# Attention values that leave TensorE transposed, in a hybrid decoder layer on eight cores

### What does this kernel compute?

```python
h = rms_norm(x, pre_norm_g)
a_u, a_v, sq, sk, sv, mq, z = split(h @ w_in)
y_a = chunked_spatial_gating(gelu(a_u), gelu(a_v), ...)      # 512 wide
y_b = sliding_window_attention(sq, sk, sv, sinks, rel_bias)  # 4 heads x 64, 2 kv heads
y_c = memory_cross_attention(mq, mk, mv)                     # 4 heads x 64, 256 memory tokens
y = concat(y_a, y_b, y_c) * silu(z)
x = x + rms_norm(y @ w_out, post_norm_g)
# window: out = (p @ v) / (sum(p) + exp(sink));  memory: out = (p @ v) / sum(p)
```

### What was edited?

V is now the stationary operand and the weights E stream: the output has features on partitions and tokens on columns. Two heads go to the two halves of the output's partitions (columns of the array), as pairs of matmuls. The sum of the weights comes from a second set of matmuls whose stationary operand is a [128, 64] block of ones, so each sum stands on all 64 partitions of its head. The transposes of y and the column of ones in V are gone; the four mixed 64-wide pieces of z and the rows of w_out are permuted on the host to fit. Sums, reciprocals and products on VectorE are now 128 x 256 elements; `den`, `rden`, `rdm` and `ybc` have one buffer each in place of two. The DMA scratch is set to 8192 bytes (it was the default of 16384).

```diff
-    nc = bass.Bass("TRN2", target_bir_lowering=False)
+    nc = bass.Bass("TRN2", target_bir_lowering=False, dynamic_dma_scratch_size=8192)
...
-    Vaug = ring("Vaug", [P, 4, 2, VW], BF16, 3)
+    Vw = ring("Vw", [P, 4, P], BF16, 3)
+    ones = sb("ones", [P, 64], BF16)
...
         def window_values(n):
...
             q.wait_ge(v_E, 2 * n + 2)
             if n:
-                q.wait_ge(v_ctr, n)
+                q.wait_ge(v_pvs, n)
...
-            for kv in range(2):
-                ev = E[(n % 4) * 2 + kv][:].rearrange("p (j g c) -> p j g c", j=2, g=2)
-                for g in range(2):
-                    h = 2 * kv + g
-                    if n % 16:
-                        q.matmul(out=o[:, h, 0:65], lhsT=ev[:, 0, g, :], rhs=vprev[:, kv, 0:65], start=True, stop=False)
-                    r = q.matmul(out=o[:, h, 0:65], lhsT=ev[:, 1, g, :], rhs=vcur[:, kv, 0:65], start=(n % 16 == 0), stop=True)
+            for c0, sums in ((0, False), (256, True)):
+                o = [bk[B_S1][ps[kv], c0:c0 + 256] for kv in range(2)]
+                if n % 16:
+                    for kv in range(2):
+                        q.matmul(out=o[kv], lhsT=ones[:] if sums else vprev[:, ps[kv]], rhs=ev[kv][:, 0:256],
+                                 start=True, stop=False)
+                for kv in range(2):
+                    r = q.matmul(out=o[kv], lhsT=ones[:] if sums else vcur[:, ps[kv]], rhs=ev[kv][:, 256:512],
+                                 start=(n % 16 == 0), stop=True)
...
         def mem_values(n):
...
-            for h in range(4):
-                for mb in range(2):
-                    r = q.matmul(out=o[:, h, 0:65], lhsT=Em[s % 2][:, h, mb, t * P:(t + 1) * P],
-                                 rhs=mvaug[s // 4][:, mb, h, 0:65], start=(mb == 0), stop=(mb == 1))
+            for c0, sums in ((0, False), (256, True)):
+                for c in range(2):
+                    for mb in range(2):
+                        for hh in range(2):
+                            h = 2 * c + hh
+                            r = q.matmul(out=bk[B_S0][hh * 64:(hh + 1) * 64, c0 + c * P:c0 + (c + 1) * P],
+                                         lhsT=ones[:] if sums else mvv[s // 4][:, mb, h * 64:(h + 1) * 64],
+                                         rhs=Em[s % 2][:, h, mb, t * P:(t + 1) * P], start=(mb == 0), stop=(mb == 1))
             r.then_inc(p_pvm, 1)
-
-        def y_transposes(n):
...
         def window_out(n):
...
-            q.tensor_tensor(out=den[i][:], in0=o[:, :, 64], in1=esink[:], op=ALU.add).then_inc(v_den, 1)
+            q.tensor_tensor(out=den[:], in0=v[:, 1, :, :], in1=esink[:].unsqueeze(2).to_broadcast([P, 2, P]),
+                            op=ALU.add).then_inc(v_den, 1)
...
-            q.reciprocal(out=rden[i][:], in_=den[i][:]).then_inc(v_rden, 1)
+            q.reciprocal(out=rden[:], in_=den[:]).then_inc(v_rden, 1)
...
+            q.tensor_tensor(out=ybc[:, 0:2, :], in0=v[:, 0, :, :], in1=rden[:], op=ALU.mult).then_inc(v_pvs, 1)
...
         def mem_out(n):
...
-            q.reciprocal(out=rdm[i][:], in_=o[:, :, 64]).then_inc(v_rdm, 1)
+            q.reciprocal(out=rdm[:], in_=v[:, 1, :, :]).then_inc(v_rdm, 1)
...
+            q.tensor_tensor(out=ybc[:, 2:4, :], in0=v[:, 0, :, :], in1=rdm[:], op=ALU.mult).then_inc(v_pvm, 1)
...
         def y_out(n):
...
-            q.wait_ge(p_ctr, n + 1)
+            q.wait_ge(v_pvs, n + 1)
+            q.wait_ge(v_pvm, n + 1)
```

More of the change, by code:

```diff
@@ L16 @@
 EPS = 1e-6
-VW = 68
 C_U, C_Q, C_K, C_MQ, C_Z, C_V, C_SV = 0, 512, 768, 896, 1152, 2176, 2688
@@ L72, in build_program @@
     emask_d = din("emask", [P, 1024])
-    sinks_d = din("sinks", [P, 4])
+    sinks_d = din("sinks", [P, 2])
     ident_d = din("ident", [P, P])
@@ L96, in build_program @@
     EBT = sb("EBT", [P, 1024])
-    esink = sb("esink", [P, 4])
+    esink = sb("esink", [P, 2])
     mhalf = sb("mhalf", [P, 4])
@@ L120, in build_program @@
     Em = [sb("Em0", [P, 4, 2, 512], BF16), wmem_bf[:].rearrange("p (h m) c -> p h m c", h=4)]
[L121 to L124, removed]
+    den = sb("den", [P, 2, P])
+    rden = sb("rden", [P, 2, P])
+    rdm = sb("rdm", [P, 2, P])
+    ybc = sb("ybc", [P, 4, P], BF16)
     yT = ring("yT", [P, 8, P], BF16, 3)
@@ L128, in build_program @@
     mkT = ring("mkT", [P, 2, 256], BF16, 2)
-    mvaug = ring("mvaug", [P, 2, 4, VW], BF16, 2)
+    mvv = ring("mvv", [P, 2, 256], BF16, 2)
     ident_f = xd[0][:, 640:768]
@@ L157, in build_program @@
     p_tr, p_pj, p_mkv, p_lg = sem("p_tr"), sem("p_pj"), sem("p_mkv"), sem("p_lg")
-    p_sp, p_pvs, p_pvm, p_ctr, p_out, p_bias = sem("p_sp"), sem("p_pvs"), sem("p_pvm"), sem("p_ctr"), sem("p_out"), sem("p_bias")
+    p_sp, p_pvs, p_pvm, p_out, p_bias = sem("p_sp"), sem("p_pvs"), sem("p_pvm"), sem("p_out"), sem("p_bias")
     a_sq, a_pj, a_mk, a_lg, a_sq2, a_const = sem("a_sq"), sem("a_pj"), sem("a_mk"), sem("a_lg"), sem("a_sq2"), sem("a_const")
@@ L359, in window_values @@
             s, t = divmod(n, 4)
-            o = bk[B_S1][:, 0:4 * VW].rearrange("p (h w) -> p h w", h=4)
-            vprev = Vaug[s % 3][:, t - 1, :, :] if t else Vaug[(s - 1) % 3][:, 3, :, :]
-            vcur = Vaug[s % 3][:, t, :, :]
+            vprev = Vw[s % 3][:, t - 1, :] if t else Vw[(s - 1) % 3][:, 3, :]
+            vcur = Vw[s % 3][:, t, :]
             q.wait_ge(v_E, 2 * n + 2)
             if n:
-                q.wait_ge(v_ctr, n)
+                q.wait_ge(v_pvs, n)
             else:
@@ L368, in window_values @@
             q.wait_ge(a_pj, s * GPS + G_SV + 1)
-            for kv in range(2):
-                ev = E[(n % 4) * 2 + kv][:].rearrange("p (j g c) -> p j g c", j=2, g=2)
-                for g in range(2):
-                    h = 2 * kv + g
-                    if n % 16:
-                        q.matmul(out=o[:, h, 0:65], lhsT=ev[:, 0, g, :], rhs=vprev[:, kv, 0:65], start=True, stop=False)
-                    r = q.matmul(out=o[:, h, 0:65], lhsT=ev[:, 1, g, :], rhs=vcur[:, kv, 0:65], start=(n % 16 == 0), stop=True)
+            ps = [slice(kv * 64, (kv + 1) * 64) for kv in range(2)]
+            ev = [E[(n % 4) * 2 + kv] for kv in range(2)]
+            for c0, sums in ((0, False), (256, True)):
[7 more added lines that the diff above has]
+                                 start=(n % 16 == 0), stop=True)
             r.then_inc(p_pvs, 1)
@@ L379, in mem_values @@
             s, t = divmod(n, 4)
-            o = bk[B_S0][:, 0:4 * VW].rearrange("p (h w) -> p h w", h=4)
             q.wait_ge(a_lg, lg_mem(s, 7) + 1)
             q.wait_ge(v_sp, 4 * (n + 1))
-            for h in range(4):
-                for mb in range(2):
-                    r = q.matmul(out=o[:, h, 0:65], lhsT=Em[s % 2][:, h, mb, t * P:(t + 1) * P],
-                                 rhs=mvaug[s // 4][:, mb, h, 0:65], start=(mb == 0), stop=(mb == 1))
-            r.then_inc(p_pvm, 1)
-        def y_transposes(n):
[L390 to L395, removed]
+            for c0, sums in ((0, False), (256, True)):
[6 more added lines that the diff above has]
+                                         rhs=Em[s % 2][:, h, mb, t * P:(t + 1) * P], start=(mb == 0), stop=(mb == 1))
+            r.then_inc(p_pvm, 1)
         def out_project(n, half):
@@ L468, in tensor @@
                     mem_logits(s, 0)
-            if has_n:
-                y_transposes(n)
             if has_b:
@@ L530, in project @@
             elif j == G_SV:
-                if s == 0:
-                    q.wait_ge(g_ms, 1)
                 if s >= 3:
                     q.wait_ge(p_pvs, 4 * (s - 2) + 1)
-                q.activation(out=Vaug[s % 3][:, :, :, 0:64], in_=o.rearrange("p (t h d) -> p t h d", t=4, h=2),
-                             func=AF.Copy).then_inc(a_pj, 1)
+                q.activation(out=Vw[s % 3][:], in_=o.rearrange("p (t c) -> p t c", t=4), func=AF.Copy).then_inc(a_pj, 1)
             elif j == G_K:
@@ L657, in mem_v @@
                 q.wait_ge(p_mkv, 4 * b + 2 + m + 1)
[L658 to L661, removed]
+                q.tensor_copy(out=mvv[b][:, m, :], in_=bk[B_LG + m][:, 0:256]).then_inc(v_mv, 1)
         def stats(n):
@@ L717, in window_out @@
         def window_out(n):
-            i = n % 2
-            o = bk[B_S1][:, 0:4 * VW].rearrange("p (h w) -> p h w", h=4)
+            v = bk[B_S1][:].rearrange("p (w g c) -> p w g c", w=2, g=2)
             q.wait_ge(p_pvs, n + 1)
@@ L722, in window_out @@
                 q.wait_ge(a_const, 2)
-            q.tensor_tensor(out=den[i][:], in0=o[:, :, 64], in1=esink[:], op=ALU.add).then_inc(v_den, 1)
+            else:
+                q.wait_ge(v_rden, n)
+            q.tensor_tensor(out=den[:], in0=v[:, 1, :, :], in1=esink[:].unsqueeze(2).to_broadcast([P, 2, P]),
+                            op=ALU.add).then_inc(v_den, 1)
             q.wait_ge(v_den, n + 1)
-            q.reciprocal(out=rden[i][:], in_=den[i][:]).then_inc(v_rden, 1)
+            if n:
+                q.wait_ge(v_pvs, n)
```

(30 more changed lines are left out.)

### What did one profiled run look like?

The page is one execution under the profiler, slowest core; times in us unless marked ns, Lnnn a source line. Parts: engine busy times, 40 slices in busy tenths (PEclk is TensorE's granted clock), DMA queues, the critical chain, the costliest instruction groups (busy, mean ns, idle before and its releaser), DMA issues.

```text
span 652.0 us, 12164 instructions; the slowest of 8 cores (648.9 to 652.0 us)
## 1 busy us (share of the span) xinstructions
PE 524.8 (80%) x3365; PEld 260.0 (40%) x3428; DVE 368.3 (56%) x1010; ACT 338.7 (52%) x580; POOL 167.9 (26%) x284
## 2 busy tenths in 40 slices
PE   0637587898889888987899888988898889998663
PEld 0315343453445444443444444534444444543220
DVE  0413505557755665566755676576556655676442
ACT  2322336465666665656657465656666555675101
POOL 5302102213322330323232223133223302241211
PEclk9987879899999999999999999999999999999768
DMA  9999961012122222222222212211222111112221
GB/s 189 226 233 192 194 116 66 33 45 86 65 101 105 89 98 98 98 98 98 98 98 98 75 70 98 105 77 66 98 98 98 67 64 65 66 66 78 85 97 65
DMA packets 25556, 64.58 MB, mean 99 GB/s; under 512 B 3473, under 2 KB 11793, under 8 KB 25490
## 3 DMA queue, kind: packets, MB, share of 16 engines
q1 hardware_dynamic: 16130, 54.88, 23.3%
q0 software_dynamic: 9360, 8.91, 10.1%
HBM read 55.92 MB, written 16.78 MB: 111 GB/s over the span
## 4 chain that ended last, share of the span: by engine, by line
PE 51%; DVE 13%; ACT 13%; issue 12%; DMA 7%; POOL 3%; DVEq 1%; ACTq 1%; POOLq 0%
PE bk L252 21%; PE bk L409 12%; DMA sb_wmem_bf<-wmem 7%; PE bk L259 7%; DVE sb_hT L641 3%; ACT sb_junk L580 3%; ACT L514 3%; DVE sb_tO L759 2%; PE bk L268 2%; DVE sb_xs L635 2%; DVE sb_vhat L685 2%; PE bk L342 2%; ACT sb_xs L490 2%; PE bk L394 2%; ACT L529 1%
## 5 line engine op out<-in xcount | busy, mean ns | idle before, releaser
L252 PE MATMUL bk<-sb_hT,sb_win_bf 128*128 128x512 bf16 x1048 | 254.0, 383 | 8.9 <-ACT sb_sztmp L525 3.4
L252 PEld LDWEIGHTS bk<-sb_hT,sb_win_bf 128*128 128x128 bf16 x1088 | 99.8, 98 | 112.0 <-issue 15.7
L409 PE MATMUL bk<-sb_wout_bf,sb_yT 128*128 128x512 bf16 x494 | 126.6, 397 | 11.1 <-DVE sb_tO L759 6.1
L759 DVE TENSOR_TENSOR sb_tO<-bk,sb_gpost 128x512 f32<-128x512 f32 x64 | 44.1, 689 | 110.8 <-ACT sb_junk L580 110.8
L409 PEld LDWEIGHTS bk<-sb_wout_bf,sb_yT 128*128 128x128 bf16 x512 | 49.6, 101 | 73.7 <-issue 23.3
L580 ACT ACTIVATE sb_junk<-bk 128x512 bf16<-128x512 f32 x64 | 38.2, 598 | 64.8 <-PE bk L409 64.8
L890 POOL TENSOR_TENSOR sb_yT<-sb_tA,sb_gu 128x512 bf16<-128x512 f32 x32 | 51.2, 1600 | 55.5 <-DVE sb_tA L704 38.9
L259 PE MATMUL bk<-sb_win_bf,sb_hT 128*128 128x512 bf16 x251 | 61.4, 388 | 2.4 <-DMA sb_win_bf<-win 1.7
L490 ACT ACTIVATE sb_xs<-sb_xa 128x1024 bf16<-128x1024 f32 x35 | 36.9, 1055 | 25.2 <-DMA sb_xa<-mem 14.0
L898 POOL TENSOR_SCALAR sb_r<-sb_ss 128x1 f32<-128x1 f32 x32 | 10.8, 338 | 151.0 <-ACT sb_junk L580 151.0
L870 POOL TENSOR_SCALAR sb_rrA<-sb_ssA 128x1 f32<-128x1 f32 x36 | 6.9, 192 | 152.0 <-ACT sb_xs L490 150.4
(11 more groups left out here) (84 smaller groups left out, 657.6 us busy)
## 6 DMA issues: line engine op xcount, KB each, us to landing
sb_xd<-x SPq DMA_DIRECT2D x32, 512.0 KB, 3.3
out<-sb_xd SPq DMA_DIRECT2D x32, 512.0 KB, 2.6
sb_xa<-x SPq DMA_DIRECT2D x31, 512.0 KB, 4.5
sb_win_bf<-win POOLq DMA_DIRECT2D x4, 1024.0 KB, 56.1
sb_xa<-mem SPq DMA_DIRECT2D x4, 512.0 KB, 15.7
sb_wout_bf<-wout POOLq DMA_DIRECT2D x2, 1024.0 KB, 37.0
sb_win_bf<-win POOLq DMA_DIRECT2D x1, 1280.0 KB, 20.4
sb_wmem_bf<-wmem POOLq DMA_DIRECT2D x1, 1024.0 KB, 47.6
```

The source lines that it names most:

```text
L252: r = q.matmul(out=o[:], lhsT=win_bf[:, k, col:col + P], rhs=hT[s % 2][:, k, :], start=(k == 0), stop=(k == 7))
L409: r = q.matmul(out=bk[B_D][:], lhsT=yT[n % 3][:, k, :], rhs=wout_bf[:, k, half * 512:(half + 1) * 512], start=(k == 0), stop=(k == 7))
L759: q.tensor_tensor(out=tO[:, hs], in0=bk[B_D][:], in1=gpost[:, hs], op=ALU.mult).then_inc(v_o, 1)
```

### How fast was the old version?

| | before |
|---|---|
| time, median of 3 | 653.59 us (653.44 to 654.6) |
| the profiled execution's own time | 653.59 us |
| its span on the slowest core | 652.0 us |
| TensorE matmul busy | 524.8 us (80%) |
| TensorE weight load busy | 260.0 us (40%) |
| VectorE busy | 368.3 us (56%) |
| ScalarE busy | 338.7 us (52%) |
| GpSimd busy | 167.9 us (26%) |

### What did the forecast say?

TensorE was taken to set the step of about 17 us wherever VectorE doesn't hold it up. A loss of +1.5 us per four steps, over eight groups and less in the start, made about +11 us: 662 us, range 646 to 676.

### What happened to the run time?

Run time went up by 6.5%.

The changed kernel took 696.55 us (median of 4, 694.42 to 698.35) against 654.02 us for the kernel before; the ratio is 1.065, 95% interval 1.061 to 1.069. It is 6.5% slower. The profiled execution has a span of 696.3 us, 44.3 us more than before. On this chip some executions of any kernel run with one die's cores at a lower clock and some per cent longer; those are left out everywhere (one of the experiments had one of 723.83 us).

The account below looks back on a forecast made before the run.

Parts of the forecast that it names:

- the price of a reciprocal: On VectorE: 5 to 8 ns per element, so 1.4 to 2.2 us for 256 elements, about +1.5 us each.
- which one hurts: VectorE chain: first reciprocal hides in 2.14 us of idle before L759; second, ahead of stats, vhat, scaling and hT, is exposed.
- step 1: Spatial matmuls: stalls counted by length, about 1.5 us lost in each of two steps of four; no slower clock included.
- the step of the z gates: One step of four: loses the stop before the transposes of y without a new stall, so wins 1.7 us.
- step 2: TensorE's matmuls per step: 1,552 columns become 4,096, counting as 2,048 if pairs run side by side; +0.2 us.
- step 3: Whole kernel: +1.5 us per four steps over eight groups, about +11 us, less in the start; the end got no term.
- the two steps whose end is held: Two steps of four where VectorE's chain already held TensorE at the spatial matmuls, up to 1.45 us; each loses about 1.5 us.
- the start: The kernel's first part: the loss of about +11 us was to be less there, by no stated amount.
- The way to the other side: VectorE's reciprocal extra is fixed, not per element: two steps lose 0.3 us each, -1.1 us per four steps, 644 us; faster: 0.26.

### Why was the prediction wrong?

The direction was right (slower), the size was not: 662 us were forecast, in a range up to 676, and the kernel took 696.55 us, 6.5% more than before and not 1.2%.

Some words first. A step is the work on one tile of 128 tokens, a group is four steps, and a stall is time in which TensorE waits. Once in each step TensorE does the spatial matmuls, and before them it waits for hT, the scaled transposed x, which VectorE writes at the end of a long chain.

**The main cause.** The reciprocals on VectorE grew from 128 x 4 to 128 x 256 elements and from 178 ns to 1,753 ns each, and one of them, the memory attention's, stands in the chain of VectorE work that TensorE waits for before the spatial matmuls. With both reciprocals replaced by copies of the same size and all the rest of the change in place the kernel took 658.67 us: 37.9 of the 42.5 us go away. With the memory attention's alone replaced it took 667.20 us, with the window attention's alone 692.1 us. A good part of this loss reaches the time through TensorE's clock, which falls behind the stalls that the reciprocals lengthen (step 1 below), so the two prices overlap and don't add.

**Right: the price of a reciprocal.** From 178 ns against 162 ns for an addition of four elements the forecast made 1.4 to 2.2 us for 256 elements. It is 1.75 us, (1,753 - 178) / 252 = 6.25 ns per element. An addition of the same 256 elements took 0.42 us, as did a copy from PSUM. The Trainium skill, page "VectorE: DVE Perf Modes", section "First, the fixed hardware budget", says that the reciprocal is an iterative divide with a repeat count of 8. It gives no time per element; the trace fits it in that the reciprocal is four times as long as an addition of the same shape, and no run here shows its inside.

**Right: which one hurts.** The forecast had the window's reciprocal hidden in VectorE's own idle time and the memory's exposed. With the window's alone made a copy the kernel took 4.5 us less (11.6 in the one execution of four in which no core's clock was lowered), with the memory's alone 29.4 us less. The hiding ends in the last steps, though. There the window's reciprocal delays the scaling that frees the output projection's bank. With the memory's made a copy already, the stretch behind the sixth group took 119.1 us with the window's reciprocal and 110.4 us without it: 4.5 us of that are waits for the bank, and in its last part the granted clock was 0.68 against 0.78.

**Failed step 1: the slower clock, which was not in the sum.** The forecast took a stall for its length. But behind stalls of 4.41 and 3.04 us TensorE came back at a granted clock of 0.54 and 0.63, and its next eight 512-column matmuls took 3.55 and 2.89 us in place of 1.89. With the work after them that is 1.6 us behind each stall, 3.2 us of each group. With matmuls of no use put into those stalls, and nothing else touched, the kernel went from 696.55 to 681.29 us and the group from 74.96 to 71.75 us. This is also why the step of the z gates, in which the forecast saw no stall at the spatial matmuls and a gain of 1.7 us, lost 0.3 (the last of the four steps, 18.55 to 18.89 us): the low clock behind the stall that opens it (1.6 us) and the matmuls' own growth (0.6 us) paid back the removed stop.

**Failed step 2: TensorE's own work.** The forecast counted columns, with pairs side by side, and gave +0.2 us a step. The pairs do run side by side, 0.11 us for each pair of 256 columns, as the lines of the changed kernel show (full-width matmuls, four pairs, full-width matmuls again):

```profile
428.45 1.89 PE L410 MATMUL bk<-sb_wout_bf,sb_yT 128*128 128x512 bf16 x8
430.27 0.30 PE L376 MATMUL bk<-sb_E,sb_Vw 128*64 128x256 bf16 x2
430.40 0.28 PE L379 MATMUL bk<-sb_E,sb_Vw 128*64 128x256 bf16 x2
430.51 0.28 PE L376 MATMUL bk<-sb_E,sb_ones 128*64 128x256 bf16 x2
430.62 0.28 PE L379 MATMUL bk<-sb_E,sb_ones 128*64 128x256 bf16 x2
430.83 1.90 PE L252 MATMUL bk<-sb_hT,sb_win_bf 128*128 128x512 bf16 x8
```

The Trainium skill, page "TensorE: Matmul & The Clock Gate", section "Part 3: Packing small matmuls — row/col tiling", says that matmuls at different tile positions of the array run at the same time; the trace agrees. But the full-width matmul starts 0.21 us behind the last pair and not 0.11, and the first pair starts 1.82 us behind the start of the eight full-width ones, where in the kernel before the next work started 1.73 us behind them. That is 0.1 us at each switch, and a step has four, two around the window's pairs and two around the memory's. The step in which nothing stalls, before or after, grew from 16.05 to 16.68 us: +0.63 us a step, 2.5 us a group, three times what was forecast.

**Failed step 3: the end.** The forecast multiplied one group by eight and took the start off. There are six groups of this pattern, which lost 32.6 us in the profiled executions. The end behind them was not looked at. Its last steps have no statistics of v but also no projections to hide VectorE; it lost 9.4 us, with 11.8 us more of waits for the output projection's bank, 7.3 us of stops before the transposes less, and a granted clock of 0.70 in place of 0.76 in its last 59 us.

By size, the lower clock is 19 us over six groups (3.2 each), TensorE's own work beyond the forecast 10 us (1.7 each) and the end 9 us. The forecast fell short by 34.5 us; its other terms were a little too high.

**The sum for one group**, from the rows: stops before the transposes of y, three of 1.71 us, -5.1; TensorE's work +2.5; spatial stalls from 1.9 to 7.5 us, +5.5; lower clock +3.2. That makes +6.1 us where the steps show +5.7. The forecast had +1.5. Step by step it had +1.5 and +1.5 for the two steps whose end is held, -1.7 for the step of the z gates and +0.2 for the last; measured are +1.7, +3.0, +0.3 and +0.6. TensorE's idle time in a group hardly changed, 7.9 us before and 8.0 us after: the removed stops came back as longer stalls elsewhere, and what the group lost is work of its own and work at a low clock.

**The forecast's own arithmetic** has two loose ends, neither of them the cause. 653.6 and +11 give 665 us; 662 takes 3 us off for the start, for which it gave no number. On the other side, two steps at +0.3, one at -1.7 and one at +0.2 make -0.9 us and not -1.1, so about 646 us and not 644.

**The way to the other side**, a reciprocal whose extra is fixed, did not come true, and its price was wrong as well: it gave 644 us, and with both reciprocals made copies the kernel took 658.67 us. A stall of 3.0 us stays there, because TensorE arrives some 1.5 us earlier (3.00 against 1.45 us) at the end of a chain whose length has hardly changed (18.17 against 17.87 us from one spatial matmul to the next), and the clock falls behind it. With eight matmuls of no use put ahead of that stall's wait as well, a group takes 69.0 us against 69.3 before: taking the transposes' stop away moved it to the next wait.

### What carries over to other kernels?

Count a transposed layout's vector work before its transposes: what was one reciprocal per token and head becomes one per output element, and at 6.25 ns an element 256 of them are 1.75 us where four were 0.18. Ask for each stall that a change removes what the same engine waits for next; here it was the end of the same VectorE chain, a few matmul groups later. And price a stall by what TensorE does behind it as well: where the granted clock comes back low behind one, read the pace of the next matmuls, not only the idle time.

### What was not expected of the hardware?

More work made the kernel faster: 22 matmuls a group without use, placed in stalls of 4.4 and 3.0 us, saved 15.3 us of 696.55.

A copy of 128 x 256 f32 from SBUF to SBUF took 0.29 us in most steps and 1.20 us when GpSimd's gate product had started 0.1 us before it; it ended just behind that. From the timeline of the kernel with both reciprocals made copies:

```profile
411.06 0.29 DVE L722 COPY sb_rden<-sb_den 128x256 f32<-128x256 f32 x1 [0.17 <-DVE sb_den L717]
```

```profile
428.11 1.16 POOL L888 TENSOR_TENSOR sb_yT<-sb_tA,sb_gu 128x512 bf16<-128x512 f32 x1
428.22 1.20 DVE L722 COPY sb_rden<-sb_den 128x256 f32<-128x256 f32 x1 [0.17 <-DVE sb_den L717]
```

The Trainium skill, page "SBUF — State Buffer", section "SBUF: two separate sides", says that VectorE and GpSimd share a pair of ports, and that for VectorE's instructions of certain kinds, an f32 copy from SBUF to SBUF among them, and GpSimd's, whichever starts first holds it for its whole length; these lines agree. The reciprocal did not show it. In the changed kernel it stands at the same place, 0.1 us behind the start of a gate product of 1.16 us, and takes 1.75 us as everywhere (all 32 lie between 1,752 and 1,754 ns):

```profile
448.74 1.16 POOL L888 TENSOR_TENSOR sb_yT<-sb_tA,sb_gu 128x512 bf16<-128x512 f32 x1
448.84 1.75 DVE L722 RECIPROCAL sb_rden<-sb_den 128x256 f32<-128x256 f32 x1 [0.17 <-DVE sb_den L717]
```
